# Two-layer encoder trunk with mixture of experts: another expert parked, another layout of the down blocks

## The diff under test

The expert whose gate and up blocks are parked is number 30 of 32 in place of 31, in each layer. The down block is laid out so that partition p holds the rows 4p to 4p + 3, where it held the rows p, 128 + p, 256 + p and 384 + p. To match, column group g of the first product computes the hidden units g, g + 4, g + 8, ... where it computed 128 adjacent ones.

```diff
-PARKED = (BODY_BLOCKS - 3, BODY_BLOCKS - 2)
+PARKED_EXPERT = EXPERTS - 2
+PARKED = (BODY_BLOCKS - 6, BODY_BLOCKS - 5)
...
                 if kind < 2:
                     w = (moe_w_gate, moe_w_up)[kind]
                     src = w[layer][i * BODY_E + e].rearrange("(p c) n -> p (c n)", c=NC)
-                    dst = ring[:, s, :]
                 else:
-                    src = moe_w_down[layer][i * BODY_E + e].rearrange("(c p) n -> p c n", p=P)
-                    dst = ring[:, s, :].rearrange("p (c n) -> p c n", c=4)
-                sp.dma_start(dst, src).then_inc(moe_landed[layer][s], 16)
+                    src = moe_w_down[layer][i * BODY_E + e].rearrange("(p c) n -> p (c n)", c=D_EXPERT // P)
+                sp.dma_start(ring[:, s, :], src).then_inc(moe_landed[layer][s], 16)
...
-                    sp.dma_start(parked[:, n], w[layer][EXPERTS - 1].rearrange("(p c) n -> p (c n)",
+                    sp.dma_start(parked[:, n], w[layer][PARKED_EXPERT].rearrange("(p c) n -> p (c n)",
...
                         for g in range(COLS):
-                            cut = BANK * c + P * g
+                            units = slice(BANK * c + g, BANK * c + BANK, COLS)
                             last = pe.matmul(pb[SLOTS * g:SLOTS * g + SLOTS, 2, 0:256],
-                                             xg[:, c, at:at + SLOTS], both[:, :, cut:cut + P],
+                                             xg[:, c, at:at + SLOTS], both[:, :, units],
```

## The program it belongs to

```python
def expert_block(args):            # for each of 32 experts, on its tokens
    tok, e = args
    xb = t[tok]
    hid = jax.nn.silu(xb @ w_gate[e]) * (xb @ w_up[e])   # 1024 -> 512
    return hid @ w_down[e]                               # 512 -> 1024
```

## Baseline

| what | value |
| --- | --- |
| time, median of three runs | 1311.25 us (1307.86 to 1313.56) |
| the profiled execution: its time, its span | 1308.72 us, 1306.9 us |
| TensorE matmul busy | 906.0 us (69%) |
| VectorE, ScalarE busy | 351.4 us, 347.6 us (27% each) |
| moved by DMA | 457.50 MB, mean 350 GB/s |
| chain that ended last | PE 44%, DMA 40%; the loads of up blocks alone 35% |
| DMA packets | 82770, of them 66304 under 8 KB |

### Its profile

The page is one execution under the profiler, slowest core; times in us unless marked ns, Lnnn a source line. Parts: engine busy times, 40 slices in busy tenths (PEclk is TensorE's granted clock), DMA queues, the critical chain, the costliest instruction groups (busy, mean ns, idle before and its releaser), DMA issues.

```text
span 1306.9 us, 20846 instructions
## 1 busy us (share of the span) xinstructions
PE 906.0 (69%) x8853; PEld 608.7 (47%) x8853; DVE 351.4 (27%) x829; ACT 347.6 (27%) x756; POOL 13.7 (1%) x29
## 2 busy tenths in 40 slices
PE   7988986475566566575879779856665567465576
PEld 5987854242333333243669657533333244232345
DVE  5756431010101111011664564110111111010125
ACT  6654331010001001011765654200100110110026
POOL 1000000000000000000000000000000000000000
PEclk9989999787889788788989889987887888887898
DMA  9833689999999999999974336899999999999981
GB/s 352 298 135 129 244 358 422 419 418 424 421 420 419 421 421 423 421 418 395 361 244 153 121 129 253 342 422 423 421 419 422 420 422 418 422 419 422 423 344 48
DMA packets 82770, 457.50 MB, mean 350 GB/s; under 512 B 9320, under 2 KB 11904, under 8 KB 66304
## 3 DMA queue, kind: packets, MB, share of 16 engines
q1 hardware_dynamic: 79920, 453.37, 85.9%
q10 hardware_dynamic: 2768, 2.88, 0.8%
HBM read 455.19 MB, written 1.05 MB: 349 GB/s over the span
## 4 chain that ended last, share of the span: by engine, by line
PE 44%; DMA 40%; DVE 5%; ACT 4%; SPq 3%; issue 3%; DVEq 0%; ACTq 0%
DMA ring<-in_moe_w_up_dram 35%; PE pb L1596 11%; PE pb L1360 8%; PE pb L1340 7%; PE pb L1567 4%; PE pb L1614 4%; PE acc L1379 3%; PE acc L1623 3%; SPq L433 3%; DMA ring<-in_ple_w_gate_dram 2%; DMA ring<-in_moe_w_down_dram 2%; PE pb L1601 1%; DVE w_lo L403 1%; DVE hT_lo L928 1%; DVE work L1146 1%
## 5 line engine op out<-in xcount | busy, mean ns | idle before, releaser
L1596 PE MATMUL pb<-ring,work 128*32 128x256 f32 x3968 | 288.2, 454 | 241.8 <-DMA ring<-in_moe_w_up_dram 241.1
L1596 PEld LDWEIGHTS pb<-ring,work 128*32 128x32 f32 x3968 | 158.2, 130 | 366.0 <-issue 321.9
L1146 DVE TENSOR_TENSOR work<-work,pb 128x128 f32<-128x128 f32 x64 | 18.4, 288 | 506.3 <-ACT work L775 506.3
L775 ACT ACTIVATE work<-pb 128x128 f32<-128x128 f32 x64 | 17.8, 278 | 481.8 <-PE pb L1596 481.8
L1614 PE MATMUL pb<-ring,work 128*32 128x256 f32 x2048 | 123.8, 382 | 26.9 <-ACT work L777 26.9
L403 DVE TENSOR_TENSOR w_lo<-ring,w_hi 128x512 fp32r<-128x512 f32 x176 | 114.6, 690 | 64.9 <-ACT w_hi L394 61.5
L394 ACT ACTIVATE w_hi<-ring 128x512 fp32r<-128x512 f32 x176 | 104.4, 631 | 89.0 <-PE pb L1340 39.5
L1151 DVE COPY work<-pb 32x256 f32<-32x256 f32 x128 | 54.3, 424 | 180.2 <-PE pb L1614 179.4
L1614 PEld LDWEIGHTS pb<-ring,work 128*32 128x32 f32 x2048 | 63.0, 109 | 69.0 <-ACT work L777 26.8
L782 ACT ACTIVATE work<-pb 32x256 f32<-32x256 f32 x128 | 47.8, 373 | 136.2 <-PE pb L1614 134.7
L1567 PEld LDWEIGHTS pb<-work,hn 128*128 128x128 f32 x512 | 62.5, 201 | 18.9 <-issue 17.4
(11 more groups left out here) (231 smaller groups left out, 952.2 us busy)
## 6 DMA issues: line engine op xcount, KB each, us to landing
ring<-in_moe_w_down_dram SPq DMA_DIRECT2D x64, 2048.0 KB, 28.8
ring<-in_moe_w_gate_dram SPq DMA_DIRECT2D x62, 2048.0 KB, 30.7
ring<-in_moe_w_up_dram SPq DMA_DIRECT2D x62, 2048.0 KB, 30.3
ring<-in_a_w_in_dram SPq DMA_DIRECT2D x7, 2048.0 KB, 16.9
ring<-in_ple_w_gate_dram SPq DMA_DIRECT2D x4, 2048.0 KB, 17.4
ring<-in_w_kv_dram SPq DMA_DIRECT2D x4, 2048.0 KB, 25.5
ring<-in_a_w_o_dram SPq DMA_DIRECT2D x2, 2048.0 KB, 18.8
parked<-in_moe_w_gate_dram SPq DMA_DIRECT2D x2, 2048.0 KB, 13.0
```

The source lines that it names most:

```text
L1596: last = pe.matmul(pb[SLOTS * g:SLOTS * g + SLOTS, 2, 0:256], xg[:, c, at:at + SLOTS], both[:, :, cut:cut + P], start=c == 0, stop=c == NC ...
```

## A guess before measuring

The prediction took the DMA engines to bound the expert stretches: 1311 us less 30 for the down layout and less 1 or 2 for parking, with little for the strided read, gives about 1281 us, 8 times in 10 between 1267 and 1309.

## Measured

The edit cost 0.84% of the run time.

| | before | after |
| --- | --- | --- |
| median | 1311.39 us (8 runs, 1307.86 to 1313.56) | 1321.89 us (8 runs, 1319.44 to 1326.82) |
| profiled execution: time, span | 1308.72, 1306.9 us | 1324.96, 1323.1 us |
| TensorE matmul busy | 906.0 us (69%) | 1091.4 us (82%) |
| DMA packets | 82770 | 58203 |

The ratio after to before is 1.0084, with a 95% interval of 1.0068 to 1.0101: the kernel became 10 us slower, where 30 us of gain had been forecast.

The account below looks back on a forecast made before the run.

Parts of the forecast that it names:

- hiding this read: First product of each expert: at twice 3.66 us, work is 13 us, under 14.5 of three blocks; little on the path.
- the size of the layout's gain: Down blocks in the expert stretches: 4.8 us in place of 5.35, 0.5 us each, about 30 us, all on the path.
- the DMA engines set the pace: Both expert stretches: DMA engines busy throughout at 412 to 417 GB/s, TensorE busy about 63% of the time.
- The dips in the 1.5 us bins: Expert stretches: three or four bins in every ten fall to about 390 GB/s, read as the down blocks.
- the forecast's 58 to 60 blocks: Down blocks, of 64, said to flow while the DMA engines are the limit, each saving 0.5 us.
- the high bins between the dips: Expert stretches: DMA rate near 435 GB/s between the falls to about 390.
- parking the last but one expert: End of each layer's experts: it runs while the last one's blocks land; 1 us or 2 per layer at best.
- The way to the other side: First product three times as long, 11 us; expert over 16 us, TensorE the limit, near 1400 us; slower by over 0.5%: 0.12.
- The sum of the prediction: Whole kernel: 1311 less 30 for the layout and less 1 or 2 for parking, about 1281 us.

## Looking back

### Why the prediction was wrong

The measured outcome, 1311.4 to 1321.9 us, is a gain of about 11 us from the down layout (alone it gave 1300.3 us) and a larger loss from reading every fourth column in the first product. With packed columns put back and all else as changed the kernel took 1304.6 us, 17.3 us less than the changed kernel. The strided read alone, put into the kernel before, cost 25 us (1336.6 us). It is the main cause. Two steps of the forecast failed: hiding this read, and the size of the layout's gain.

**That the DMA engines set the pace and a doubled first product hides behind them: failed at both ends of each stretch of experts.** The forecast had allowed for a product of twice the length, 13 us of work for each expert under the 14.5 us of its blocks. The size was right: the 64 matmuls of a first product went from 3.66 to 7.43 us, both at the full granted clock. In the middle it did hide; from 320 to 600 us the kernel with packed columns and the changed one both moved 426 GB/s. What the forecast left out is that a rate comparison holds only while the ring is neither full nor drained.
- At the start eight blocks are already there and TensorE sets the pace: it started its first three experts at 178.26, 189.07 and 199.68 us without waiting for a block. It frees slots more slowly, so that from 173 to 195 us the DMA engines moved 258 GB/s, against 339 with packed columns put back and 325 in the kernel before.
- At the end the last experts' blocks arrive at the DMA rate while three experts of work are left. In layer 1 TensorE started them at 1249.77, 1260.37 and 1270.96 us, 10.6 us apart, the second and third without a wait, where packed columns give 6.8 us. From the landing that released the first of them to the start of the next stage it took 36.8 us after the change, 28.6 before, and 28.1 with packed columns put back. The three first products account for these last 8.7 us: against the packed ones they were longer by 2.2, 3.8 and 3.8 us, 9.8 in all (the packed first one followed a wait of 10.6 us and took 5.29 us), and some 1.1 us of that filled a time in which the packed kernel was held up by its gate block instead.

Between the changed kernel and the one with packed columns throughout, layer 0 differs by 3.4 us up to the landing for the third last expert and by 8.3 us behind it, layer 1 by 4.7 and 8.7 us: two thirds to seven tenths of the loss are paid at the end. With packed columns in the last eight experts alone, 8.4 us of layer 0's 11.7 us came back, all of them behind that landing. These stretches are of one execution each, and whole executions of the packed kernel spread over 9 us, so the split is good to a microsecond or two. That the part ahead of the landing is lost at the start and not in the middle is argued from the rates: 81 GB/s less over 22 us is 1.8 MB, about 4 us at 427 GB/s (an estimate).

**That the down blocks flow at about 390 GB/s, and laid out in one run will flow at 435, which saves 0.5 us each and 30 us in all: right in kind, mis-sized.** The dips in the 1.5 us bins did go, and the layout alone made the kernel 11 us faster (1300.3 us). But the rate rose from 421 to 427 GB/s and not to 435. Per expert of 6.29 MB that is 14.94 against 14.73 us, 0.2 us in place of 0.5; 11 us over the forecast's 58 to 60 blocks is 0.19 us each. What failed is taking the high bins between the dips, near 435, for a rate that the DMA engines would hold: in the changed kernel, where all blocks are laid out alike, bins of 1.5 us range from 382 to 492 around a mean of 427, and runs of six bins (9 us) within 60 us still average from 417 to 435. So 437 over six bins between two dips of the kernel before told little of a lasting rate, which the means over 280 us do. Whether gate and up blocks did move faster than 427 GB/s between the slow ones stays open.

**That parking the last but one expert is worth 1 or 2 us per layer at best: nothing was seen.** Parking the other expert alone took 1314.3 us, ratio 1.0017 (0.999 to 1.0044). It removes a wait of TensorE of 1.3 us, but the next stage then waited for its gate block anyway, landed at 625.78 us in that trace. With the new layout and packed columns the median was 1304.6 us with the new parking and 1300.3 us with the old; the two intervals (0.9932 to 0.9971 and 0.9892 to 0.9949) overlap, so whether parking costs a few microseconds stays open.

**The way to the other side** was drawn as three times the length and TensorE as the limit all through, 1400 us. It needed less: twice the length, and only the ends of each stretch. The sum of the prediction, 30 plus 1 or 2 us of gain, should have read 11 us of gain less a loss that was measured at 17 us with the new layout and parking and at 25 us with the old; why the two differ was not settled.

### What to carry to other kernels

A layout change that makes one engine's transfers long can put the stride on another engine's read: compare both, and price the stride at the ends of a streamed stretch, not by the average rate. "It hides behind the DMA" is a statement about the middle; count the work that is left when the last block lands, and the slots that must be freed before the stream can start. Here a read of every second column kept the first product near packed speed (the kernel took 1301.3 us), but with hidden units that meet other down rows than in the reference; the partition that a hidden unit lands on must match the runs of the down rows, and no kernel that does both was tried.

### What the runs showed of the hardware

A float32 moving operand read with a step of 4 elements (16 bytes), in four column groups of 32, took 632 ns in the mean for a matmul of 256 columns, and 64 of them, which overlap, 7.43 us. Packed it took 450 to 459 ns in the mean and 3.66 us at the full clock; with a step of 2 elements (8 bytes) 459 ns, and 3.84 us at the full clock, 5% more than packed. The kernel with every second column took 1301.3 us, the one with every fourth 1321.9 us. Two things differ between these deals: how many elements a group takes from a 16-byte stretch (four, two or one), and how many groups read that stretch side by side (one, two or four). No run here has one of them without the other, so that the step within a group is what costs is likely and not shown.

The Trainium skill, page SBUF — State Buffer, section on door 1, the DMA port swizzle, describes reads of SBUF as going through 16-byte lines that run at full bandwidth with at least two hits in each line. Both steps agree with that sentence: two floats of a line were all but free (3.84 us for 64 matmuls in place of 3.66), one was not (7.43 us). The same place also says that four float32 may be strided for free; at a step of four these runs measured twice the time, so for a float32 moving operand dealt over four column groups the measurement decides against it.

The granted clock was higher where TensorE worked more: from 320 to 600 us it was 0.85 with packed columns, where TensorE was busy 172 of 280 us, and 0.95 with the strided read, busy 217 of 280 us. The first product that follows a wait of 10 us shows it (5.29 us for 64 matmuls in place of 3.64 at the full clock), while the strided one took 7.45 us even after a wait of 4.39 us.

A change that looks like pure timing can change the work itself where the data decide it: the kernel with packed columns in the last eight experts of each layer ran 5952 matmuls of the first product in place of 3968, a second round of one layer, and took 1789.7 us.
